# Memory attention moved behind the layer norm and between the output panels, one more convolution tap on TensorE, and unused matmuls in TensorE's waits

### What does this kernel compute?

```python
def memory_attention(q, q_g, mem_k, mem_v):
    b, s, _ = q.shape
    q = rms_norm(q.reshape(b, s, MEM_HEADS, HEAD_DIM), q_g)
    sc = jnp.einsum('bshd,bmhd->bhsm', q, mem_k).astype(jnp.float32) * (HEAD_DIM ** -0.5)
    p = jax.nn.softmax(sc, axis=-1).astype(mem_v.dtype)
    o = jnp.einsum('bhsm,bmhd->bshd', p, mem_v)
    return o.reshape(b, s, MEM_WIDTH)

def conv_mixer(h, w_in, b_glu, dw_w, dw_b, ln_g, ln_b, memq_g, w_out, mem_k, mem_v):
    proj = h @ w_in
    a = proj[..., :CONV_CH] + b_glu[:CONV_CH]
    gate = proj[..., CONV_CH:2 * CONV_CH] + b_glu[CONV_CH:]
    q_mem = proj[..., 2 * CONV_CH:]
    u = a * jax.nn.sigmoid(gate)
    u_pad = jnp.pad(u, ((0, 0), (CONV_WIDTH - 1, 0), (0, 0)))
    c = lax.conv_general_dilated(
        u_pad, dw_w[:, None, :], window_strides=(1,), padding='VALID',
        dimension_numbers=('NWC', 'WIO', 'NWC'), feature_group_count=CONV_CH) + dw_b
    c = jax.nn.silu(layer_norm(c, ln_g, ln_b))
    m = memory_attention(q_mem, memq_g, mem_k, mem_v)
    return jnp.concatenate([c, m], axis=-1) @ w_out

def moe_swiglu(h, router, we_gate, we_up, we_down):
    logits = (h @ router).astype(jnp.float32)
    top_v, top_i = lax.top_k(logits, TOP_K)
    ...
```

### Which lines change?

- TensorE takes 13 taps of the convolution, VectorE 18.
- The convolution's taps are no longer mixed with the memory attention. The memory projection follows the query projection directly; the norms of queries and keys and all taps of VectorE come before the layer norm.
- The scores of the attention's two pairs of heads are computed in the layer norm: the first pair's between the mean and the variance, the second pair's between the variance and the spread. The layer norm's sums move from the banks `SC` to `TB`, and the attention's scores and outputs use `SC`.
- Exponentials, transposes, products with the values and the turn of the output follow the layer norm, between panels of the output projection. The panels are ordered so that those that don't read the attention come first; the host stores them in that order.
- `warm(n, bank)` issues n matmuls of 128x256 whose result nobody reads: 5 at the start, 6 ahead of the output projection, and 4, 7, 5, 22 and 9 around the router and the first gather.

The diff, cut to its core (what is left out hands the banks through `attention`, and moves one wait of the second memory's load, one panel of work for GpSimd's power operations):

```diff
 PAD = TAPS - 1
-TAPS_PE = 12
+TAPS_PE = 13
 TAPS_V = TAPS - TAPS_PE
...
 
-            return L[2 * (w.n["g"] % 2) + x]
+            return SC[x]
+
+        def lone_output(w, i):
+
+            return SC[i % 2]
 
...
                     i.then_inc(w.s.nss, 1)
                     w.n["n"] += 1
             for step in range(4):
-                split_to(w, w.n["p"] + 1 + step)
                 diagonals(2, step * TAPS_PE // 4, (step + 1) * TAPS_PE // 4)
-            chunk(w, 2, last)
+                split_to(w, w.n["p"] + 2 + (step + 1) // 2)
+            w.n["p"] += 2
+            w.n["g"] += 1
             head_squares(w, ((s_ev, 4), [(z[:, :, 0:256], PT[:, 0, 0, :].rearrange("p (t n) -> p t n", t=T))]))
-            turned_heads(w, [(qkT[:, 0:2, :], 2, sp("cvq"))])
-            turned(w, lambda k: sp("mem_g", k, 1))
+            e.wait_ge(w.s.used, w.at("p", SLOTS))
+            for q in range(4):
+                turned_group(w, q, lambda k: sp("mem_g", k, 1))
+                split_to(w, min(w.n["p"] + 3 + q, w.n["p"] + 4))
             chunk(w, 4, last)
             head_squares(w, ((s_ev, 5), [(mkv[:, :, 0:256], PT[:, 0, 1, :].rearrange("p (t n) -> p t n", t=T))]))
+            turned_heads(w, [(qkT[:, 0:2, :], 2, sp("cvq"))])
             turned_heads(w, [(mkT, 2, sp("memk"))])
-            attention(w, [(1, False, None, 6 + i) for i in range(2)], SLOTS_MEM)
             for c in range(3):
                 e.wait_ge(s_cen, c + 1)
                 act(u[:, 2 * c:2 * c + 2, 0:S], cacc[:, 2 * c:2 * c + 2, :], ACT.Square).then_inc(s_lsq, 1)
...
                     act(chi[:, k, :], cacc[:, k, :], ACT.Silu, scale=sp("lng", k, 1), bias=sp("lnb", k, 1))
                     i = act(cacc[:, k, :], cacc[:, k, :], ACT.Silu, scale=sp("lng", k, 1), bias=sp("lnb", k, 1))
                 i.then_inc(s_lhi, 1)
-            chunk(w, 4, last)
-            turned_early(w, lambda k: sp("cvf", k, 1))
-            chunk(w, 4, last)
+            attention(w, [(1, False, None, 6 + i) for i in range(2)], SLOTS_MEM, lone_output,
+                      lambda s: split_to(w, w.n["p"] + 4 + max(s + 1, 0)) if s < 3 else None)
+            w.n["p"] += 8
+            w.n["g"] += 2
+            for q in range(2):
+                split_to(w, w.n["p"] + q)
+                turned_group(w, q, lambda k: sp("cvf", k, 1))
+            split_to(w, w.n["p"] + 2)
             turned_late(w, lambda k: sp("cvf", k, 1))
             squares(w, h, (s_h, 2))
...
 
+            def settled(w, np_):
+
+                w.n["p"] += np_
+                e.wait_ge(w.s.used, w.at("p", SLOTS))
+                e.wait_ge(w.s.free, w.at("g", 2))
+                w.n["g"] += 1
+                return L[2 * ((w.n["g"] - 1) % 2)], L[2 * ((w.n["g"] - 1) % 2) + 1]
+
             def mean_square(w):
...
 
+                if scored is not None:
+                    return scores(scored)
+
                 def copies(i):
...
             mean_square(w)
             add_taps(0)
             glu(2, tapped_chunk(3))
-            banks = chunk(w, 2, last)
+            taps(8)
+            banks = settled(w, 2)
             for t in range(T):
                 w.link(v.tensor_copy(z[:, t, 0:256], banks[t][:, 0:256]))
             e.sem_inc(A.free)
             e.sem_inc(s_ev)
-            taps(2)
-            head_sums(w, PT[:, 0, 0, :].rearrange("p (t n) -> p t n", t=T), 32, 4)
-            taps(6)
-            head_scale(w, z[:, :, 0:256], 32, 4, 0)
-            taps(4)
-            turned_heads(w, [(qkT[:, 0:2, :], 2, sp("cvq"))])
             for q in range(4):
                 turned_group(w, q, lambda k: sp("mem_g", k, 1))
-                taps(2)
-            banks = tapped_chunk(2)
+                split_to(w, min(w.n["p"] + 2 + q, w.n["p"] + 4))
+                if q == 2:
+                    taps(2)
+            taps(6)
+            banks = settled(w, 4)
             e.wait_ge(w.s.nr, 2)
             for t in range(T):
                 i = v.tensor_scalar(mkv[:, t, :], banks[t][:, :], norm_cols(w, 1)[:, t:t + 1], None, ALU.mult)
             w.link(i)
             e.sem_inc(A.free)
             e.sem_inc(s_ev)
-            taps(2)
-            head_sums(w, PT[:, 0, 1, :].rearrange("p (t n) -> p t n", t=T), 32, 4)
+            head_sums(w, PT[:, 0, 0, :].rearrange("p (t n) -> p t n", t=T), 32, 4)
             taps(6)
-            head_scale(w, mkv[:, :, 0:256], 32, 4, 1)
-            taps(2)
+            head_scale(w, z[:, :, 0:256], 32, 4, 0)
+            head_sums(w, PT[:, 0, 1, :].rearrange("p (t n) -> p t n", t=T), 48, 4)
+            split_to(w, w.n["p"] + LOOK)
+            taps(4)
+            head_scale(w, mkv[:, :, 0:256], 48, 4, 1)
+            taps(6)
+            add_taps(1)
+            turned_heads(w, [(qkT[:, 0:2, :], 2, sp("cvq"))])
+            taps(12)
             turned_heads(w, [(mkT, 2, sp("memk"))])
-            add_taps(1)
-            taps(8)
-            left = 6 * TAPS_V - w.taps
-            attention(w, [([plain], False, [BIG, BIG], False, 6 + i) for i in range(2)], SLOTS_MEM, lone_bank,
-                      lambda s: taps((s + 1) * left // 4 - s * left // 4))
+            taps(6 * TAPS_V - w.taps)
             add_taps(2)
             e.wait_ge(s_mean, 1)
             for c in range(3):
-                v.scalar_tensor_tensor(cacc[:, 2 * c:2 * c + 2, :], SC[1][:, 0:S].unsqueeze(1).to_broadcast([P, 2, S]),
+                v.scalar_tensor_tensor(cacc[:, 2 * c:2 * c + 2, :], TB[0][:, 0:S].unsqueeze(1).to_broadcast([P, 2, S]),
                                        -1.0 / CONV, cacc[:, 2 * c:2 * c + 2, :], ALU.mult, ALU.add).then_inc(s_cen, 1)
+            memory = [([plain], False, [BIG, BIG], False, 6 + i) for i in range(2)]
+            attention(w, memory, SLOTS_MEM, scored=0)
             e.wait_ge(s_lvar, 1)
-            v.tensor_scalar(stat[:, 8:8 + T], SC[0][:, S:S + T], 1.0 / CONV, LN_EPS, ALU.mult, ALU.add).then_inc(s_ln, 1)
+            v.tensor_scalar(stat[:, 8:8 + T], TB[1][:, S:S + T], 1.0 / CONV, LN_EPS, ALU.mult, ALU.add).then_inc(s_ln, 1)
             e.wait_ge(s_lnp, 2)
             for t in range(T):
                 i = v.tensor_scalar(sg[:, 0, t * P:(t + 1) * P], ident, stat[:, 8 + t:9 + t], None, ALU.mult)
             i.then_inc(s_dg, 1)
+            attention(w, memory, SLOTS_MEM, scored=1)
             e.wait_ge(s_rall, 1)
             for c in range(3):
                 v.tensor_tensor(cacc[:, 2 * c:2 * c + 2, :], cacc[:, 2 * c:2 * c + 2, :],
-                                SC[0][:, 0:S].unsqueeze(1).to_broadcast([P, 2, S]), ALU.mult).then_inc(s_lsc, 1)
+                                TB[1][:, 0:S].unsqueeze(1).to_broadcast([P, 2, S]), ALU.mult).then_inc(s_lsc, 1)
             for c in range(3):
                 e.wait_ge(s_lhi, c + 1)
                 v.tensor_tensor(clo[:, 2 * c:2 * c + 2, :], cacc[:, 2 * c:2 * c + 2, :],
                                 chi[:, 2 * c:2 * c + 2, :].bitcast(F32), ALU.subtract).then_inc(s_llo, 1)
-            add_rows(w, chunk(w, 4, last), 0, s_h)
-            turned_early(w, lambda k: sp("cvf", k, 1))
-            add_rows(w, chunk(w, 4, last), 1, s_h)
+            attention(w, memory, SLOTS_MEM, lone_output, None, lambda s: split_to(w, w.n["p"] + 4 + s))
+            banks = settled(w, 6)
+            add_rows(w, banks, 0, s_h)
+            w.n["p"] += 2
+            for q in range(2):
+                split_to(w, w.n["p"] + q)
+                turned_group(w, q, lambda k: sp("cvf", k, 1))
+            split_to(w, w.n["p"] + 2)
+            w.n["p"] -= 2
+            add_rows(w, settled(w, 2), 1, s_h)
             turned_late(w, lambda k: sp("cvf", k, 1))
             mean_square(w)
             e.wait_ge(w.s.nr, w.n["n"])
...
 
+            def warm(n, bank):
+
+                for i in range(n):
+                    mm(bank[:, 0:S], ident, const[:, 0:S], start=True, stop=True)
+
             def turn(w, tiles):
...
 
+                if scored is not None:
+                    return scores(scored)
+                e.wait_ge(w.s.free, w.at("g", 2))
+
                 def transposes(i, j):
...
             e.wait_ge(s_in[0], 16)
+            warm(5, SC[0])
+
             def taps(c, begin, end):
...
             taps(0, 0, 2 * TAPS_PE)
             chunk_features(w)
             chunk_tokens(w, xhi, xlo, [4, 4], width=256, pitch=256)
-            taps(1, 0, 16)
+            chunk_tokens(w, xhi, xlo, FULL, before=turn_rows(w, mbuf, (s_in[3], 16)))
+            taps(1, 0, 2 * TAPS_PE)
             e.wait_ge(A.zrdy, 1)
             turn(w, [(c * S + t * P, z[:, t, c * P:(c + 1) * P]) for c in range(2) for t in range(T)])
-            chunk_tokens(w, xhi, xlo, FULL, before=turn_rows(w, mbuf, (s_in[3], 16)))
-            taps(1, 16, 2 * TAPS_PE)
-            taps(2, 0, 8)
+            taps(2, 0, TAPS_PE)
             e.wait_ge(A.zrdy, 2)
             turn(w, [(c * S + t * P, mkv[:, t, c * P:(c + 1) * P]) for c in range(2) for t in range(T)])
-            taps(2, 8, 11)
```

(98 more changed lines are left out.)

### What does the profiler show before the change?

How to read it: one execution, slowest core, us unless ns; L and a number is a source line. 1 busy time by engine, 2 the same in 40 slices (tenths; PEclk the granted TensorE clock), 3 DMA queues, 4 the chain that set the end, 5 groups by cost and what they waited for, 6 DMA issues and landing times.

```text
span 2338.7 us, 36462 instructions
## 1 busy us (share of the span) xinstructions
PE 2222.7 (95%) x11778; PEld 1900.7 (81%) x11778; DVE 1729.8 (74%) x2316; ACT 1426.4 (61%) x1958; POOL 44.4 (2%) x35
## 2 busy tenths in 40 slices
PE   7889998869999999999999999799989999998998
PEld 7679986768888888888888888688779878877987
DVE  7756656569898989998989999765576546557654
ACT  6444444448787878778777788544545434454543
POOL 0000005000000000000000000000000000000000
PEclk9899999969999999999999999899999999999999
DMA  5225553049999999999999999855245555524554
GB/s 215 78 94 188 185 188 139 10 161 355 360 356 352 359 347 361 345 369 347 361 362 352 376 346 366 294 177 192 66 159 193 189 179 177 191 65 153 198 190 144
DMA packets 152640, 557.79 MB, mean 239 GB/s; under 512 B 16912, under 2 KB 17040, under 8 KB 152336
## 3 DMA queue, kind: packets, MB, share of 16 engines
q1 hardware_dynamic: 152032, 554.53, 66.4%
q10 hardware_dynamic: 432, 1.02, 0.1%
HBM read 554.44 MB, written 1.05 MB: 238 GB/s over the span
## 4 chain that ended last, share of the span: by engine, by line
PE 83%; issue 7%; DVE 5%; ACT 4%; DMA 1%; POOL 0%; DVEq 0%; SPq 0%; POOLq 0%; ACTq 0%
PE L L1621 65%; PE L L1674 9%; PE TB L1684 2%; PE L L1638 2%; PE SC L1934 2%; PE L L1778 1%; ACT diag L691 1%; PE SC L1942 1%; ACT SMX L630 1%; PE SC L1834 1%; DVE cacc L1145 1%; DMA raw<-w 1%; DVE wlo L912 1%; DVE SMX L1027 1%; ACT whi L538 1%
## 5 line engine op out<-in xcount | busy, mean ns | idle before, releaser
L912 DVE TENSOR_TENSOR wlo<-deep,whi 128x1024 fp32r<-128x1024 f32 x675 | 796.1, 1220 | 58.5 <-ACT whi L538 40.6
L538 ACT ACTIVATE whi<-deep 128x1024 fp32r<-128x1024 f32 x675 | 706.5, 1061 | 126.1 <-PE L L1621 117.2
L912 DVE TENSOR_TENSOR wlo<-raw,whi 128x1024 fp32r<-128x1024 f32 x368 | 446.0, 1226 | 300.0 <-ACT whi L538 293.7
L538 ACT ACTIVATE whi<-raw 128x1024 fp32r<-128x1024 f32 x368 | 383.9, 1058 | 366.0 <-PE L L1621 246.9
L1621 PE MATMUL L<-whi,xhi 128*128 128x512 f32 (+1 forms) x1392 | 549.2, 395 | 8.6 <-DVE wlo L912 5.1
L1621 PE MATMUL L<-whi,xlo 128*128 128x512 f32 (+1 forms) x1392 | 542.1, 389 | 0.0
L1621 PE MATMUL L<-wlo,xhi 128*128 128x512 f32 (+1 forms) x1392 | 542.0, 389 | 0.0
L1621 PEld LDWEIGHTS L<-whi,xhi 128*128 128x128 f32 x1392 | 262.4, 189 | 65.6 <-DVE wlo L912 9.3
L1621 PEld LDWEIGHTS L<-whi,xlo 128*128 128x128 f32 x1392 | 262.2, 188 | 55.4
L1621 PEld LDWEIGHTS L<-wlo,xhi 128*128 128x128 f32 x1392 | 262.6, 189 | 52.1
L1621 PE MATMUL L<-whi,mhi 128*128 128x512 f32 x448 | 175.9, 393 | 0.0
(11 more groups left out here) (302 smaller groups left out, 2960.3 us busy)
## 6 DMA issues: line engine op xcount, KB each, us to landing
deep<-wm SPq DMA_DIRECT2D x679, 512.0 KB, 5.5
raw<-w SPq DMA_DIRECT2D x368, 512.0 KB, 3.9
mbuf<-mem SPq DMA_DIRECT2D x2, 1024.0 KB, 9.1
const<-const SPq DMA_DIRECT2D x1, 1312.0 KB, 7.4
out<-hn SPq DMA_DIRECT2D x2, 512.0 KB, 2.6
h<-x ACTq DMA_DIRECT2D x1, 512.0 KB, 5.3
h<-x SPq DMA_DIRECT2D x1, 512.0 KB, 5.1
mbuf<-gfin SPq DMA_DIRECT2D x1, 512.0 KB, 4.1
```

The costliest lines, as they stand in the source:

```text
L538: act(whi[:, p % SLOTS, :], slots[:, slot, :], ACT.Copy).then_inc(w.s.hi, 1)
L912: v.tensor_tensor(wlo[:, p % SLOTS, :], slots[:, (p - first) % len(loaded), :], whi[:, p % SLOTS, :].bitcast(F32), ALU.subtract).then_inc( ...
```

### How fast was the old version?

| | |
|---|---|
| time, median of 3 runs | 2340.07 us (2338.56 to 2340.46) |
| the profiled execution's own time, its span | 2340.59 us, 2338.7 us |
| TensorE matmuls busy | 2222.7 us (95%) |
| TensorE weight loads busy | 1900.7 us (81%) |
| VectorE busy | 1729.8 us (74%) |
| ScalarE busy | 1426.4 us (61%) |
| mean granted clock of TensorE | 0.975 |

### Did it help?

The edit hardly moved the run time (-0.28%).

The changed kernel took 2332.71 us, the median of 7 executions (2330.88 to 2335.18), beside 2338.66 us for the kernel before in the same comparison (2335.72 to 2341.42). The ratio is 0.9972, with a 95% interval of 0.9961 to 0.9983: about 6 us faster, some half of the 11 us forecast, and inside the range.

The account below looks back on a forecast made before the run. VectorE was taken to bound the kernel before the layer norm and TensorE behind it, with TensorE at its lower clock at the router. Mixer 4 us plus router 7 us made 11 us: 2329 us, range 2317 to 2337.

Parts of the forecast that it names:

- the router's part: At the router, unused matmuls hold the clock up: gather saves 3.2 us, router's matmuls perhaps 2, first expert panels 2; 7 us.
- the mixer's part: In the mixer, the layer norm starts about 9.5 us earlier, 6.1 us is lost behind it: gain 3.4 us, say 4.
- The router's own matmuls: At the router, 48 small matmuls of 10.42 us, too light to hold the clock, save perhaps 2 of a possible 4.7 us.
- The unused matmuls lie in waits and should delay nothing: Wherever unused matmuls are added, they fill TensorE's waits and were to cost no time.
- The layer norm's earlier start: Ahead of the layer norm, VectorE sheds 13.1 us of attention, waits and taps, less 3.5 us idling: about 9.5 us earlier.
- The guess that VectorE would idle: Ahead of the memory projection's end, VectorE idles some 3.5 us because few taps are placed there.
- the forecast's other terms: Ahead of the layer norm, 10.6 us of attention and waits leave VectorE, against some 3.5 us of new idling.
- What the mixer pays back: Behind the layer norm's start, attention on TensorE 5.7 us, waits 1.5, scores 0.7, less 1.8 for the clock: 6.1 us lost.
- The waits: Behind the layer norm, waits for the attention's exponentials add 1.5 us.
- The higher clock in the projection: In the output projection, six unused matmuls ahead let it start at the higher clock, saving 1.8 us.
- The 13th tap: Ahead of the layer norm, TensorE gets six more taps in all, taking another 2.5 us off VectorE.
- The matmuls at the start: At the kernel's start, the unused matmuls change nothing.

### Why the prediction came out right in sign and half in size

The main cause of the gain is the unused matmuls around the router, which bring TensorE to the higher of its two levels (2.4 GHz) for most of that stretch. Put alone into the kernel before, they took it from 2339.24 to 2333.06 us, ratio 0.9976 (0.9965 to 0.9986); the change without them took 2339.05 us, ratio 1.0004 (0.9995 to 1.0013). The whole change has 0.9972 (0.9961 to 0.9983). The new order of the mixer is worth nothing that the times can show. The forecast was 11 us, 7 of them from the router and 4 from the mixer; about 6 came. The sign was right by the router's part, and the size was half because the mixer's part did not come.

- **The router, 7 us forecast, 6.8 in the trace.** The granted clock from 485 to 505 us had been 0.50 after TensorE had idled and done small matmuls; now it is 1.00. The 48 router matmuls went from 10.42 to 8.04 us (2.4, forecast 2), the gather from 7.07 to 3.78 us (3.3, forecast 3.2), the first 48 expert matmuls from 13.41 to 11.53 us (1.9, forecast 2). The router's own matmuls were forecast to be too light to hold the clock, and are: in the changed kernel's trace it is 0.89 from 470 to 475 us, then 0.50 to 480 and 0.59 to 485 us, and back at 1.00 behind it. The Trainium skill ("TensorE: Matmul & The Clock Gate", Part 1) says that activity releases the throttle and idling brings it back; this trace agrees, with 0.50 where TensorE was busy for 0.18 of 10 us and 1.00 where it was busy for 9.99. That the sum came out so near is in part luck: the next point cost 2.2 us that were not counted, and 1.4 us came back uncounted between the ranks' first matmul and the gather (12.24 us before, 10.86 after), where the ranks' own small matmuls ran faster.
- **"The unused matmuls lie in waits and should delay nothing": wrong.** Ten matmuls between the router's products and the ranks took 4.47 us where the wait had been 2.29, so the ranks began 2.2 us late. TensorE works in order, and the filler ran at the lower clock, at twice the length it was fitted for. The 44 ahead of the gather took 9.60 us in the changed kernel and just fitted, as they did with 12 taps on TensorE; with the old mixer they took 11.12 us and with six more unused matmuls in the layer norm 12.56 us, and held the gather back by 1.3 and 3.1 us.
- **The layer norm's earlier start, 9.5 us forecast, 10.8 in the trace.** The mechanism was right: with the attention gone from ahead of it, VectorE did 28 taps and one copy in 11.59 us without a gap, and the layer norm started at 118.09 instead of 128.89 us. The guess that VectorE would idle some 3.5 us ahead of the memory projection's end was near (one wait of 4.1 us there). That the number fits is in part luck, for 2.5 us of it were the 13th tap's: with 12 taps the new order's layer norm still started at 118.40 us, so 10.5 us came from the order alone, where the forecast's other terms give 7.1. What made the order worth more is not worked out.
- **What the mixer pays back, 6.1 us forecast, 10.3 in the trace: the step that failed.** The attention's own matmuls on TensorE were put at 5.7 us and are about that. The waits were put at 1.5 us and are 3.2 from the first output panel to the next layer: 0.9 for the exponentials, which ScalarE starts only after all its SiLUs and a 1.28 us table load, 0.6 for a copy, 0.9 for the attention's last output, 0.8 for the next layer's input. The higher clock in the projection was put at 1.8 us; it gave about 1.1, since 32.70 less 3.2 of waits, 5.8 of attention and 0.9 of turns is 22.8 us for the panels, and they had taken 24.84 less 0.9, so 23.9. The layer norm was put at 0.7 us more and is 1.5: the two sets of scores take 1.77 and 1.76 us of TensorE, only part of which falls into its waits, and the mean's last four matmuls took 2.06 us against 1.14 before, at a granted clock of 0.76 over the layer norm (0.75 before). And 0.9 us more came at the entry into the feed-forward layer, which the forecast left out. Of the 4 us expected of the mixer (3.4 by its own terms, rounded up), 0.5 was there in the trace, and none in the times.
- **The 13th tap, 2.5 us of the sum: wrong as a gain.** With 12 taps the changed order took 2333.70 us (ratio 0.9980, 0.9970 to 0.9989) and its layer norm started at 118.40 us, 0.3 us later. With 13 taps and nothing else the kernel before got slower, 2341.17 us against 2339.24 (1.0014, 1.0004 to 1.0023). The sum counted VectorE's six operations less, on the ground that VectorE bounds the stretch ahead of the layer norm. That holds for part of it only: in the kernel before, the chain goes through TensorE from 112.27 to 125.80 us, 13.5 of the 21.3 us from 107.60 to 128.89, and with 13 taps from 115.27 to 134.22 us, TensorE's own taps among it. The sum also left out the six diagonals that ScalarE makes on the path ahead of the memory projection, whose transposes ended 3.06 us later; 0.7 us of that are transposes that ran slower (1.98 against 1.30 us for eight), and no run parts the diagonals from the rest.
- **The matmuls at the start, forecast to change nothing.** In the trace the five, ten in the profile, take 4.64 us and hold the first transposes back from 10.95 to 12.58 us; the first 24 projection matmuls then take 2.87 instead of 4.70 us. The convolution's first taps began at 41.93 us instead of 40.76. There is no gain to be seen; no run took them out alone.

What stays open: how often the clock falls in the new order's layer norm. Of five traces of kernels with that order, two have the 24 variance matmuls at the lower level (5.21 us each, layer norms of 16.49 and 17.08 us: the change without the router's filler, and with 12 taps), one lies between (3.98 us), and two have them under 3 us (the full change, 2.77 and 14.09 us, and the change without five of the filler, 2.93 and 13.72 us). In the two slow ones the next layer's first matmul comes at 168.78 and 168.13 us, later than the 166.31 us of the kernel before; in the other three at 164.56 to 164.88 us. So at that point the new order is 1.4 to 1.8 us ahead of the kernel before or 1.8 to 2.5 us behind it. That this is why the times show nothing of it is likely, but not shown: each kernel has one trace, and several are of the slowest executions of their kernel. Six more unused matmuls ahead of the mean gave 2331.26 us from five executions (0.9952 to 0.9979), which doesn't tell it from the change. Also not told apart are the last 0.04% between the full change and the router's filler alone, and what each of the filler's five groups earns: only the one of five matmuls ahead of the ranks was left out by itself (2334.34 us, ratio 0.9978, 0.9969 to 0.9987, no gain to be seen).

### What carries over to other kernels?

Where TensorE waits on a long serial chain of small operations, unused matmuls can be worth more than a new order of real work, but count each at the lower clock when you fit it into a wait: TensorE finishes it before it takes the real one. When work is moved off the engine that bounds one stage, price it on the engine that bounds the stage it goes to, with the waits of the other engines in that new place; of 10.8 us won ahead of the layer norm 10.3 were lost behind it. And when work moves to an engine, look also at the engine that prepares its operands, and ask which of the two engines the chain goes through in that stretch: being busy does not make an engine the bound.

### What did the runs show of the hardware?

- The granted clock in the profile's rows is not to be relied on at the start of a trace. From 7.90 to 12.60 us the row of the changed kernel says 1.00, while its unused matmuls last 634 ns each (median); the same form lasts 379 ns around the router, where the row says 1.00 too. The trace's first record of the clock is later than 12.60 us, so the first 1.00 rests on none:

```profile
7.90:12.60 4.70, 4.66 (x12) 3.66 (x13) 2.48 (x8) 1.73 (x2) 0.03 (x1) 1.00 1.03 411
```

```profile
L1720 PE MATMUL L<-const x94: 377/379/774, 464.9 to 501.9; 128*128 128x256 f32 x94
...
L1720 PE MATMUL SC<-const x10: 634/634/796, 7.9 to 11.9; 128*128 128x256 f32 x10
```

- The moment at which the clock changes is not fixed by the program. The same 44 matmuls at the same place, with the same filler ahead of them, took 9.60, 11.12 and 12.56 us in three kernels, and the variance 2.77 or 5.21 us in two that are alike up to there. The Trainium skill ("TensorE: Matmul & The Clock Gate", Part 1) says that the number of slow matmuls at a start varies from run to run of the same kernel; these traces show the like in the middle of one.
- A fall in the second layer's attention, which no part of the change touches, cost 1.9 us in the trace of the changed kernel (granted clock 0.89 from 390 to 465 us against 0.93; one group of 16 matmuls took 3.69 us against 2.01): it had been 0.5 us ahead of the kernel before at 179 us, and was 1.4 us behind at the end of that layer's output projection (465.07 against 463.70 us). With effects of this size moving about, a stage is better compared by its own length than by the total.
